# Two projection blocks move from memory attention's heads to the steps of gated linear attention, and several orders change

### Which function is being tuned?

```python
(hq, hi, hff, hfb, hg, nq, nk, nv, cq, g_hg, g_na, g_ca) = split_cols(h @ w_in[l])
y_hg = hgrn2_branch(hq, hi, hff, hfb, hg, lower_bounds[l], hg_gnorm[l], w_hg_o[l])   # gated linear attention
y_na = neighbourhood_attention(nq, nk, nv, na_rpb[l], w_na_o[l])                     # 8 heads
y_ca = memory_cross_attention(cq, mem_n, w_mem_kv[l], w_ca_o[l])                     # 4 heads
merged = jax.nn.sigmoid(g_hg) * y_hg + jax.nn.sigmoid(g_na) * y_na + jax.nn.sigmoid(g_ca) * y_ca
x = x + merged @ w_out[l]
x = x + conv_ffn(rmsnorm(x, norm_ffn[l]), w_up[l], conv_w[l], conv_b[l], w_down[l])
```

### Which lines change?

The four heads of memory attention have one woven piece each, between scores and transposes. The two blocks (four pieces) that this leaves over go to steps 3 and 9 of gated linear attention. Besides, orders change in seven places: the sigmoid of a gate runs on ScalarE after the last scores are taken and not before them, and another gate and the silu behind the copies of the output; the weight splits and the operand splits in the output projection of that branch swap places; half of block 17's split runs behind the first head's probabilities; splits in the last two steps of the first feed-forward come earlier; in RWKV two splits are moved, and the turn of the values goes by column halves, so that its first half waits for two blocks of values and not for four.

```diff
@@ -750,11 +750,12 @@
     def turn_tokens(q):
 
         src = (t.page[4], t.page[11], t.page[9])[q // 4]
-        b, c0 = q % 4 // 2, q % 2 * 4
+        b, c0 = (q % 4 // 2, q % 2 * 4) if q < 8 else (q % 2, q % 4 // 2 * 4)
         if q == 0:
             pe.wait_ge(s["rw_dec"], 1)
+        if q in (8, 10):
+            pe.wait_ge(s["u_evac"], SEG["rw_v"] + q - 6)
         if q == 8:
-            pe.wait_ge(s["u_evac"], SEG["rw_v"] + 4)
             pe.wait_ge(s["rw_centre"], 1)
         if q < 4:
             pe.wait_ge(s["rw_bonus_sb"], q + 1)
@@ -1239,12 +1240,12 @@
 
 
 HG_STEPS = [(level, hh) for level in ("same", 64, *LEVELS, 128) for hh in range(2)]
-BLOCK_STEPS = (0, 1, 2, 4, 5, 7, 8, 10, 12, 13, 15)
+BLOCK_STEPS = (0, 1, 2, 3, 4, 5, 7, 8, 9, 10, 12, 13, 15)
 
 
 def step_block(i):
 
-    return 30 + BLOCK_STEPS.index(i) if i in BLOCK_STEPS else None
+    return 28 + BLOCK_STEPS.index(i) if i in BLOCK_STEPS else None
 
 
 def hg_bank(i):
@@ -1280,7 +1281,7 @@
 
 def woven_pieces(g):
 
-    return range(2 * g, 2 * g + 2)
+    return range(2 * g, 2 * g + 2) if g < NA_H else range(NA_H + g, NA_H + g + 1)
 
 
 def att_buf(t, g):
@@ -1766,23 +1767,22 @@
         elif at_:
             high(BLK["w_in"] + at_)
             take_gates(at_)
-        if i == len(HG_STEPS) - 2:
-            act.wait_ge(s["u_evac"], SEG["w_in"] + 40)
-            gate(8)
         if 1 <= i <= 4 or i == 17:
             take_scores(i - 1)
     join()
     take_scores(17)
+    act.wait_ge(s["u_evac"], SEG["w_in"] + 40)
+    gate(8)
+    highs("na_o", 1, 1)
     gate(9)
-    highs("na_o", 1, 1)
-    gate(2)
-    f(t.page[4], t.page[4], ACT.Silu).then_inc(s["hg_silu"], 1)
     for q in range(4):
         c = slice(q * 512, (q + 1) * 512)
         act.wait_ge(s["hg_av"], q + 1)
         f(t.page[13][:, c], ps[:, 4 + q, :], ACT.Copy, scale=HG_D ** -0.5).then_inc(s["hg_o"], 1)
         act.wait_ge(s["hg_o"], q + 1)
         f(t.page[6][:, c], t.page[13][:, c], ACT.Square).then_inc(s["hg_sq"], 1)
+    gate(2)
+    f(t.page[4], t.page[4], ACT.Silu).then_inc(s["hg_silu"], 1)
     high(BLK["ca_o"], (0,))
     for q in range(4):
         if q == 0:
@@ -1798,9 +1798,9 @@
     operand_high("hg", t.page[13], t.page_r[6], lambda q: act.wait_ge(s["hg_out"], q + 1))
     highs("ca_o", 1, 1)
     for q in range(4):
-        highs("hg_o", q, 1)
         if q:
             operand_quarter("merged", t.page[10], t.page_r[11], q - 1)
+        highs("hg_o", q, 1)
     operand_quarter("merged", t.page[10], t.page_r[11], 3)
     highs("w_out", n=3)
 
@@ -1840,12 +1840,13 @@
                     high(blk[1], (0,))
                     late(*step)
                     high(blk[1], (1,))
+                    high(blk[2], (0,))
                     end(*step)
+                    high(blk[2], (1,))
+                    high(blk[2] + 1, (0,))
                     early(i * 2 + 2, i * 4 + 4, 0, False)
-                    high(blk[2])
                     continue
                 if last and fi == 0:
-                    high(blk[0], (0,))
                     late(*step)
                     high(blk[0], (1,))
                     high(blk[1])
@@ -2009,7 +2010,7 @@
     def take_turned(first, n):
         for q in range(first, first + n):
             dst = (t.page[5], t.page[6], t.page[1])[q // 4]
-            b, half = q % 4 // 2, q % 2
+            b, half = (q % 4 // 2, q % 2) if q < 8 else (q % 2, q % 4 // 2)
             act.wait_ge(s["rw_t"], q + 1)
             f(dst[:, b * D + half * 512:b * D + (half + 1) * 512], ps[:, 4 + q % 4, :], ACT.Copy).then_inc(s["rw_t_sb"], 1)
 
@@ -2307,7 +2308,7 @@
             if after:
                 after(q)
 
-    def attention(g0, heads, scale, dst, between=None, behind=lambda: None):
+    def attention(g0, heads, scale, dst, between=None, behind=lambda half: None):
 
         def pre(g):
             st = (g % 2) * 8
@@ -2334,7 +2335,7 @@
             tt(low_, ps[rows, 7, 0:high_.shape[1]], high_.bitcast(F32), ALU.subtract).then_inc(s["att_low"], 1)
 
         pre(g0)
-        behind()
+        behind(0)
         for g in range(g0, g0 + heads):
             if g + 1 < g0 + heads and not between:
                 pre(g + 1)
@@ -2347,6 +2348,8 @@
             ins.then_inc(s["att_prob"], 1)
             if g > g0:
                 low_out(g - 1)
+            else:
+                behind(1)
             if between:
                 if g + 1 < g0 + heads:
                     pre(g + 1)
@@ -2515,7 +2518,7 @@
             expo(3)
 
     attention(0, NA_H + CA_H, branch_scale, lambda g: branch_out(t, g), projection_piece,
-              lambda: lows("w_in", 17, 1))
+              lambda half: low(BLK["w_in"] + 17, (half,)))
 
     def gated(m):
 
@@ -2587,14 +2590,16 @@
     for k in range(4):
         n = SEG["hg_o"] + k
         c = slice(k * 512, (k + 1) * 512)
-        low(BLK["hg_o"] + k)
+        if k:
+            operand_quarter("merged", t.page[10], t.page_r[11], t.page_r[10], k - 1)
         dve.wait_ge(s["piece_done"], 2 * (BLK["hg_o"] + k) + 2)
         tt(t.work[:, c], ps[:, n % BANKS, :], t.page[2][:, c], ALU.mult).then_inc(s["u_evac"], 1)
         dve.wait_ge(s["u_evac"], n + 1)
         tt(t.page[10][:, c], t.page[10][:, c], t.work[:, c], ALU.add).then_inc(s["merged"], 1)
-        if k:
-            operand_quarter("merged", t.page[10], t.page_r[11], t.page_r[10], k - 1)
+        if k < 3:
+            low(BLK["hg_o"] + k)
     operand_quarter("merged", t.page[10], t.page_r[11], t.page_r[10], 3)
+    low(BLK["hg_o"] + 3)
     residual("w_out", then="ffn0")
 
 
@@ -2654,12 +2659,12 @@
                     low(blk[1], (0,))
                     step(i * 2 + 1, i * 4 + 2, 1)
                     low(blk[1], (1,))
-                    end(i * 2 + 1, 1)
+                    low(blk[2], (0,))
+                    end(i * 2 + 1, 1, lambda: low(blk[2], (1,)))
+                    low(blk[2] + 1, (0,))
                     early(i * 2 + 2, 0)
-                    low(blk[2])
                     continue
                 if last and fi == 0:
-                    low(blk[0], (0,))
                     step(i * 2 + 2, i * 4 + 4, 0)
                     low(blk[0], (1,))
                     low(blk[1], (0,))
@@ -2846,17 +2851,17 @@
     dve.wait_ge(s["rw_kkn"], 1)
     dve.wait_ge(s["rw_exp"], 3)
     tt(t.page[3], t.page[3], t.page[4], ALU.mult)
-    lows("lora2", n=1)
     dve.wait_ge(s["u_evac"], SEG["rw_r"] + 4)
     dve.wait_ge(s["piece_done"], 2 * BLK["lora2"] + 2)
     for k in range(KT):
         c = slice(k * T, (k + 1) * T)
         ins = stt(t.work[:, c], t.page[7][:, c], par(t, "rwkv_r_k_2", k), t.page[8][:, c], ALU.mult, ALU.mult)
     ins.then_inc(s["rw_bonus_in"], 1)
+    lows("lora2", n=1)
     mixed("rw_v")
+    lows("mem2_v", 0, 1)
     link(tt(t.page[4], t.page[4], t.page[12], ALU.mult))
     tt(t.page[4], t.page[4], t.page[11], ALU.mult)
-    lows("mem2_v", 0, 1)
     tt(t.page[11], t.page[8], t.page[11], ALU.mult)
     dve.tensor_copy(t.pc[:, :].rearrange("p (a b) -> p a b", b=1),
                     t.page[2].rearrange("p (a b) -> p a b", b=CH)[:, :, CH - 1:CH])
```

### What did one profiled run look like?

The page is one execution under the profiler, slowest core; times in us unless marked ns, Lnnn a source line. Parts: engine busy times, 40 slices in busy tenths (PEclk is TensorE's granted clock), DMA queues, the critical chain, the costliest instruction groups (busy, mean ns, idle before and its releaser), DMA issues.

```text
span 1939.5 us, 40494 instructions
## 1 busy us (share of the span) xinstructions
PE 1869.5 (96%) x16812; PEld 1770.1 (91%) x16812; DVE 1411.7 (73%) x1798; ACT 1025.7 (53%) x1375; POOL 43.8 (2%) x42
## 2 busy tenths in 40 slices
PE   7999998999999999999888999999999999999998
PEld 7998998899998899999887999999999999999997
DVE  6686579777777877798664757778777758658776
ACT  6565576755555444568532554445443575545443
POOL 0000000000000000000043000000000000000000
PEclk9999999999999999999999999999999999999999
DMA  6843333354554455544400435555555544534553
GB/s 231 249 165 138 115 145 115 116 208 164 186 184 163 152 195 177 187 158 153 150 27 3 174 109 195 178 190 179 190 195 177 190 175 154 191 113 177 192 192 112
DMA packets 52316, 313.38 MB, mean 162 GB/s; under 512 B 13536, under 2 KB 13792, under 8 KB 14944
## 3 DMA queue, kind: packets, MB, share of 16 engines
q1 hardware_dynamic: 51760, 308.42, 45.0%
q10 hardware_dynamic: 432, 3.15, 0.4%
HBM read 310.50 MB, written 1.05 MB: 161 GB/s over the span
## 4 chain that ended last, share of the span: by engine, by line
PE 58%; DVE 5%; ACT 1%; issue 1%; DVEq 0%; ACTq 0%
PE ps L309 29%; PE ps L373 15%; PE ps L376 8%; DVE wl L2195 2%; PE ps L841 1%; PE ps L856 1%; DVE pages L2783 1%; PE ps L1086 1%; ACT wh L1472 1%; DVE pages_r L2218 0%; PE ps L806 0%; PE ps L994 0%; PE ps L1151 0%; PE ps L1065 0%; DVE norm L2248 0%
## 5 line engine op out<-in xcount | busy, mean ns | idle before, releaser
L2195 DVE TENSOR_TENSOR wl<-raw,wh 128x1024 fp32r<-128x1024 f32 x576 | 688.2, 1224 | 361.5 <-ACT wh L1472 357.2
L1472 ACT ACTIVATE wh<-raw 128x1024 fp32r<-128x1024 f32 x575 | 588.1, 1051 | 299.5 <-PE ps L309 165.6
L309 PE MATMUL ps<-pages_r,wh 128*128 128x256 f32 x2480 | 542.5, 285 | 23.1 <-DVE wl L2195 17.0
L309 PE MATMUL ps<-pages_r,wl 128*128 128x256 f32 x1680 | 476.6, 284 | 0.0
L309 PEld LDWEIGHTS ps<-pages_r,wh 128*128 128x128 f32 x2480 | 420.4, 193 | 27.0 <-issue 13.6
L309 PE MATMUL ps<-norm_r,wh 128*128 128x256 f32 x2336 | 430.6, 285 | 1.7 <-DVE wl L2195 1.1
L309 PEld LDWEIGHTS ps<-norm_r,wh 128*128 128x128 f32 x2336 | 365.7, 192 | 5.0 <-issue 3.2
L373 PE MATMUL ps<-norm_r,wh 128*128 128x512 f32 x1408 | 354.6, 394 | 3.6 <-DVE wl L2195 1.7
L309 PE MATMUL ps<-norm_r,wl 128*128 128x256 f32 x1184 | 335.0, 283 | 0.0
L309 PEld LDWEIGHTS ps<-pages_r,wl 128*128 128x128 f32 x1680 | 323.8, 193 | 0.0
L373 PEld LDWEIGHTS ps<-norm_r,wh 128*128 128x128 f32 x1408 | 253.1, 189 | 50.7 <-issue 2.4
(11 more groups left out here) (338 smaller groups left out, 1783.0 us busy)
## 6 DMA issues: line engine op xcount, KB each, us to landing
raw<-in_stream SPq DMA_DIRECT2D x287, 1024.0 KB, 4.8
pages<-in_rpb SPq DMA_DIRECT2D x32, 64.0 KB, 5.7
pages<-in_mem SPq DMA_DIRECT2D x2, 512.0 KB, 6.7
raw<-in_stream SPq DMA_DIRECT2D x2, 512.0 KB, 8.8
x<-in_x SPq DMA_DIRECT2D x1, 1024.0 KB, 12.6
pages<-in_mem ACTq DMA_DIRECT2D x1, 1024.0 KB, 5.0
pages<-in_gmlp_b ACTq DMA_DIRECT2D x1, 1024.0 KB, 4.5
pages<-in_gmlp_w ACTq DMA_DIRECT2D x1, 1024.0 KB, 6.7
```

The lines of the kernel that those rows point to most:

```text
L309: mm = pe.matmul(out, left, right, start=start and q == 0, stop=stop and q == 2, skip_group_check=True)
L1472: f(t.wh[(2 * b0 + hf) % PIECE_SLOTS][:], t.raw[b0 % 2][:, hf * 1024:(hf + 1) * 1024], ACT.Copy).then_inc(s["high_done"], 1)
L2195: tt(t.wl[i][:], t.raw[b0 % 2][:, hf * 1024:(hf + 1) * 1024], t.wh[i][:].bitcast(F32), ALU.subtract).then_inc(s["low_done"], 1)
```

### How fast was the old version?

| | before |
|---|---|
| median of three runs | 1946.26 us (1942.34 to 1946.57) |
| profiled execution | 1941.31 us, span 1939.5 us |
| TensorE busy | 1869.5 us, 96% |
| VectorE busy | 1411.7 us, 73% |
| ScalarE busy | 1025.7 us, 53% |
| granted TensorE clock, mean | 0.998 |

### Did it help?

The kernel needs nearly the same time, 0.37% more.

The kernel after takes 1950.71 us (median of 11 runs, 1947.34 to 1953.38); the kernel before, beside it, 1943.43 us (11 runs, 1940.48 to 1946.57). The ratio is 1.0037, with a 95% interval of 1.0030 to 1.0045: slower by 7.3 us.

The account below looks back on a forecast made before the run. The prediction took TensorE to bound the kernel, so gains must come from its waits. The move at 3 us slower and the orders at -8.5 + 1.5 = -7 summed to -4 us: 1942.5 us, range 1936.5 to 1949.

Parts of the forecast that it names:

- The steps 7.5 us longer: Gated linear attention's steps: two added blocks can fill only part of 5.8 us of TensorE waits, making the steps 7.5 us longer.
- About 7 us of waiting in the four heads: Memory attention: TensorE waits 1.3 to 2.5 us per head for ScalarE's copy of turned scores, about 7 in all.
- The move alone: 3 us slower: Moving two blocks from memory attention into the steps: -11.5 + 7 + 7.5 = 3 us slower.
- ScalarE's chain ends some 1.5 us later, which sets the next projection: After gated linear attention's last scores: the gate now runs there, so ScalarE's chain to the normed output ends 1.5 us later.
- The mended orders give back 8.5 us: New orders outside the move: shorter TensorE waits give -8.5 us; with 1.5 us lost on ScalarE's chain, -7.
- Waits for weight splits outside the start: TensorE's 9.4 us of these waits: the end of the first feed-forward and RWKV should give back 4 us.
- the end of the first feed-forward: Together with RWKV, expected to give back 4 us of the waits for weight splits.
- the first attention head: New orders at the first attention head expected to give back 1 us of waits.
- The merged operand's quarters: Waits for the merged operand's quarters expected to give back 1.5 of 4.6 us.
- the bonus sum's wait: RWKV: the wait for the bonus sum expected to give back 1 us.
- the value turn's: RWKV: the 1.6 us wait for the value turn expected to give back 1 us.

### Why was the prediction wrong?

The forecast was 4 us faster than the first three runs' 1946.26 us, that is 1942.5 us, with a range up to 1949. The measured time is 1950.71 us, 7.3 us slower than the kernel before beside it (1943.43 us).

**The main cause.** Two parts of the change cost about 6 us each, and the gains of the others make up for one of them only. The move of the two blocks alone makes the kernel 5.9 us slower (1950.29 against 1944.44 us). The new places of two gates and a silu on ScalarE cost 6 to 8: with them alone undone the changed kernel takes 1944.71 us instead of 1950.71. All orders without the move come to 1944.92 us, no change. Each of the two expensive parts first costs a few microseconds on TensorE's path and then brings a wait behind which TensorE's clock is granted at half.

**"The steps 7.5 us longer" was right.** The steps of gated linear attention, which receive the two blocks, grew by 8.0, and VectorE's work in them by 4.9 (82.73 - 77.85; 4.5 in the forecast). Each block is 5.8 us of matmuls. The first went in at 5.3 us of its 5.8, because that stretch had 0.6 us of waits; the second at 2.7, because it met 3.6 us of waits. A total of waits over a stage says little of what a block put into one step will fill.

**"About 7 us of waiting in the four heads" was right.** Without the blocks, TensorE was to wait for ScalarE's copy of the turned scores in each head of memory attention. The waits with the move alone are 1.69, 2.18, 1.25 and 1.74 us, 6.9 in all. With the copy of the turned scores put first on ScalarE three of them fell to 0.7 us, which shows who held them; the second stayed at 2.0, held, as the trace reads, by VectorE's decay exponent through ScalarE's next exponential.

**"The move alone: 3 us slower" was mis-sized, for the clock was left out of the sum.** The forecast added 11.5 us less work in the heads, 7 us of waits there and 7.5 us in the steps, and put the clock at nothing; the move measured 5.9 us. Behind the 2.18 us wait the granted clock is 0.72 over 6 us, that is 3.4 us at the lower level of 1.2 GHz, and four score matmuls take 1.91 us instead of 1.03. Half clock for 3.4 us of work costs 1.7 us by estimate, and 3 + 1.7 is close to the 4.9 us by which the end of the steps came later with the move alone. In the memory head the half clock came in all four traces with single pieces, and in neither of the two with double pieces. The Trainium skill, in "TensorE: Matmul & The Clock Gate", section "Terms", gives the penalty of cold time as that time times one minus the ratio of the pulses that pass, half here; the trace nearly agrees (1.91 against 1.03 us for the same four matmuls, so 46% of that time was lost).

**"ScalarE's chain ends some 1.5 us later, which sets the next projection" named the wrong engine and left out the clock.** ScalarE's last step for the norm came 1.4 us later, as forecast. But the projection started 2.7 us later against the last scores, because VectorE sets its start: VectorE stood 7.29 us for the silu, which had gone behind the four copies of the output, and then had four products, a weight split and four gate operations to do before the normed output. TensorE, which no longer waited 1.7 and 0.8 us on the way, gathered these into one wait of 5.4 us, and about it the clock is at half for 6.8 us. TensorE worked 3.5 of these in the changed kernel, and 6.0 and 5.6 in the two other traces with this order (without the move, and with the copy first); half of that, 1.8 to 3.0 us, is the estimated price. In the three traces with the short waits (before, the move alone, the gates put back) the clock stays at full there. So the traces account for 4.5 to 5.7 us of the measured 6 to 8.

**"The mended orders give back 8.5 us" was too much.** The other new orders were to shorten waits of TensorE. Waits for weight splits outside the start fell from 9.4 us (21.4 - 12.0) to 8.4 (20.2 - 11.8), not by 4; in the other traces they are 7.0 to 9.5 with the new orders and 10.2 without. At the end of the first feed-forward nothing came back: a wait of 2.2 us for a split and one of 1.2 for a normed operand became 1.6 and 2.4. In the first attention head waits of 1.6 and 0.6 us became one of 1.8. The merged operand's quarters gave the 1.5 forecast or more (4.6 to 2.4 us, and to 3.0 in the other traces). In RWKV the bonus sum's wait (1.0), a split's (2.1) and the value turn's (1.6) all went, but a new one of 3.6 us appeared: VectorE now splits the next piece before four products of 2.3 us, and the piece after that only behind them.

```profile
940.46 2.36 DVE L2196 TENSOR_TENSOR wl<-raw,wh 128x1024 fp32r<-128x1024 f32 x2 [0.26 <-ACT wh L1473]
942.73 2.28 DVE L2863 TENSOR_TENSOR pages<-pages 128x2048 f32<-128x2048 f32 x1
...
951.77 2.35 DVE L2196 TENSOR_TENSOR wl<-raw,wh 128x1024 fp32r<-128x1024 f32 x2
```

These rows are VectorE's after, in order of time; TensorE waits from 949.5 to 953.1 us. The profile names no releaser for this wait, but the first of the two splits in the last row ends at about that time. Half clock goes with this wait too, in each of the four traces that have it (a clock of 0.83 over 950 to 960 us in this one; 1.00 before, over 930 to 960); TensorE worked 3.1 to 5.7 us at it, which costs an estimated 1.6 to 2.8 us. What the orders without the gates and the silu were worth together is the difference of two runs, the changed kernel with the gates put back and the move alone: 1944.71 - 1950.29 = -5.6 us, against the -8.5 forecast.

**What the clock took in all.** Each run has its mean granted clock, and one minus it, times the span, is the full-speed time that the half clock could have cost, an upper bound since part of it falls on waits. The means over the runs (those of the kernel after were taken earlier than the others):

| kernel | runs | mean span, us | mean clock | bound, us | mean span less bound, us |
|---|---|---|---|---|---|
| before | 26 | 1942.9 | 0.9957 | 8.4 | 1934.5 |
| after | 11 | 1948.6 | 0.9931 | 13.5 | 1935.2 |
| move alone | 5 | 1949.1 | 0.9938 | 12.1 | 1937.0 |
| orders alone | 12 | 1943.7 | 0.9928 | 13.9 | 1929.7 |
| after, gates put back | 11 | 1942.6 | 0.9957 | 8.3 | 1934.3 |
| after, copy first | 9 | 1947.7 | 0.9926 | 14.5 | 1933.2 |

By this bound the change would be about even without the clock (1935.2 against 1934.5): of the 5.7 us between the mean spans, the bounds differ by 5. The orders alone would be 4.8 us faster than before, and the clock takes that back. The move alone is 2.5 us behind by the last column, close to the 3 us forecast. Putting the gates back brings the mean clock back to that of before.

What stays open is which of the scattered low stretches belong to the change. In the profiled execution after, TensorE works in seven. Three are those above, behind waits that the change brought: in the second memory head, at the projection and in RWKV. At 878 and 1080 us two lie behind waits of 2.4 us that the kernel before has too, at 626 us one lies behind a wait of 2.4 us that was 1.2 before, and at 1063 us one lies behind no long wait. The execution of before ran at full clock in all these places; its own single stretch under work, at 595 us, followed a split's wait of 2.2 us. The traces account for 4.5 to 5.7 us of the gates' and the silu's 6 to 8 and for 4.9 of the move's 5.9; the rest is not shown. No run held the waits fixed and changed the clock alone. The Trainium skill, in "TensorE: Matmul & The Clock Gate", section "What's actually happening", says that one kernel can show different numbers of cold matmuls from run to run; the runs here agree in that the clock varies: the 26 of the kernel before have mean clocks from 0.991 to 0.998.

### What carries over to other kernels?

Price a moved block by the waits of the steps that receive it, one by one, and price the hole it leaves by what the next engine has queued ahead of the operation that ends the wait. Where TensorE is nearly always busy, several short waits and one long one are not an even trade: the waits of 1.7 and 0.8 us here left the clock at full in all three traces that have them, and the one of 5.4 us went with half clock in all three that have it. Before work moves to a later place on one engine, look for what other engines wait for: here the silu went behind four copies, and VectorE, whose queue sets the start of the next projection, stood 7.29 us for it.

### What did the runs show of the hardware that was not expected?

A single wait of 2.0 to 2.2 us in the second memory head was followed by 3.4 us at half clock in each of the four traces that have it. Half clock also went with the waits of 3.6 us in RWKV (four traces of four) and of 5.4 us at the projection (three of three). A wait of 2.4 us in RWKV's output projection was followed by half clock in the trace after (its first matmuls take 0.77 us instead of 0.48) and not in the trace before, so a wait of this length does not decide it alone. The shortest wait that half clock followed in an attention head is one of 1.8 us in the first head, in two of the four traces that have it. The busy share hides all this: TensorE is 96% busy in both pages, with 1869.5 us of work in one and 1877.2 in the other for the same 16812 matmuls.
